# Five stage transitions of a two-block network, taken in two halves of the tokens

**Trace summary.** One profiled execution on the slowest core, in us unless ns is written; L12 is line 12 of the kernel. 1 busy time (PEld: TensorE's weight loads), 2 busy tenths in 40 slices (PEclk: granted clock), 3 DMA queues, 4 the chain that ended last, 5 costly groups with the idle time before them and its releaser, 6 DMA issues.

```text
span 2432.4 us, 29452 instructions
## 1 busy us (share of the span) xinstructions
PE 2309.2 (95%) x10264; PEld 1863.7 (77%) x10264; DVE 1401.7 (58%) x2060; ACT 866.9 (36%) x1158; POOL 162.7 (7%) x96
## 2 busy tenths in 40 slices
PE   7999999989999988999999988999998998999997
PEld 2788888768887867787778766888886886888885
DVE  4556866669999765664745547555425445333322
ACT  4533443245554332323223224443223223444321
POOL 0000000026673000000000000000000000000000
PEclk9999999999999999999999998999999999999998
DMA  6442214412334524232332324666432232333331
GB/s 267 130 138 70 70 57 156 147 63 93 103 94 158 174 69 129 70 128 87 103 121 70 104 71 127 192 190 195 155 95 73 92 104 69 98 98 94 98 95 52
DMA packets 72938, 273.73 MB, mean 113 GB/s; under 512 B 8096, under 2 KB 8480, under 8 KB 71456
## 3 DMA queue, kind: packets, MB, share of 16 engines
q1 hardware_dynamic: 53424, 199.74, 25.9%
q10 hardware_dynamic: 19440, 72.96, 9.4%
HBM read 270.57 MB, written 2.10 MB: 112 GB/s over the span
## 4 chain that ended last, share of the span: by engine, by line
PE 88%; DVE 6%; issue 3%; ACT 2%; DMA 1%; DVEq 0%; POOL 0%; SPq 0%; ACTq 0%
PE bank L416 83%; PE bank L729 1%; PE bank L826 1%; DVE rstd L464 1%; DVE rt L1820 1%; DVE hx_lo L472 1%; DVE tnorm L479 0%; PE bank L447 0%; DVE rv_lo L1861 0%; DMA ident<-in_ident 0%; PE bank L449 0%; DVE res L1787 0%; PE bank L625 0%; DVE rstd L1689 0%; DVE rt L1817 0%
## 5 line engine op out<-in xcount | busy, mean ns | idle before, releaser
L416 PE MATMUL bank<-hx_hi,w_hi 128*128 128x512 f32 x1792 | 711.1, 397 | 40.1 <-DVE hx_lo L472 35.0
L416 PE MATMUL bank<-hx_hi,w_lo 128*128 128x512 f32 x1792 | 704.0, 393 | 0.0
L416 PE MATMUL bank<-hx_lo,w_hi 128*128 128x512 f32 x1792 | 703.9, 393 | 0.0
L375 DVE TENSOR_TENSOR w_lo<-w_raw,w_hi 128x1024 fp32r<-128x1024 f32 x306 | 374.7, 1225 | 506.9 <-ACT w_hi L367 500.2
L367 ACT ACTIVATE w_hi<-w_raw 128x1024 fp32r<-128x1024 f32 x350 | 369.1, 1055 | 486.2 <-PE bank L416 445.7
L416 PEld LDWEIGHTS bank<-hx_hi,w_hi 128*128 128x128 f32 x1792 | 340.7, 190 | 116.6 <-issue 40.8
L416 PEld LDWEIGHTS bank<-hx_hi,w_lo 128*128 128x128 f32 x1792 | 339.9, 190 | 72.0
L416 PEld LDWEIGHTS bank<-hx_lo,w_hi 128*128 128x128 f32 x1792 | 340.6, 190 | 70.9 <-issue 0.9
L1749 DVE SCALAR_TENSOR_TENSOR bank<-zpad,cols,bank 128x512 f32<-128x512 f32 x352 | 233.8, 750 | 11.7 <-ACT bank L1325 11.6
L416 PE MATMUL bank<-hid_hi,w_hi 128*128 128x512 f32 x528 | 209.5, 397 | 1.5 <-POOL hid_lo L2005 1.5
L416 PE MATMUL bank<-hid_hi,w_lo 128*128 128x512 f32 x528 | 210.8, 399 | 0.0
(11 more groups left out here) (294 smaller groups left out, 2748.3 us busy)
## 6 DMA issues: line engine op xcount, KB each, us to landing
w_raw<-in_wstream SPq DMA_DIRECT2D x350, 512.0 KB, 3.6
ada_raw<-in_ada_nk ACTq DMA_DIRECT2D x128, 512.0 KB, 3.7
ada_w<-in_ada_kn SPq DMA_DIRECT2D x8, 1024.0 KB, 18.8
dec<-in_dec ACTq DMA_DIRECT2D x4, 960.0 KB, 4.7
x_tok<-in_x SPq DMA_DIRECT2D x1, 2048.0 KB, 8.7
out_x<-out_tok SPq DMA_DIRECT2D x4, 512.0 KB, 2.9
crow<-in_crow SPq DMA_DIRECT2D x3, 512.0 KB, 22.8
ctx_tok<-in_ctx SPq DMA_DIRECT2D x1, 1024.0 KB, 10.5
```

What stands on the lines that cost most here:

```text
L375: nc.vector.tensor_tensor(w_lo[nb.at % RING][:], w_raw[nb.at % RAW][:], w_hi[nb.at % RING][:].bitcast(F32), ALU.subtract).then_inc(lo_read ...
L416: ins = nc.tensor.matmul(out_ap, s, m, start=first and at == 0, stop=last and at == n - 1)
```

**Starting point.**

| what | before |
|---|---|
| median of 3 runs (lowest to highest) | 2432.79 us (2431.32 to 2433.99) |
| the profiled execution: its own time, its span | 2434.14 us, 2432.4 us |
| TensorE busy (matmul), share of the span | 2309.2 us, 95% |
| VectorE busy, ScalarE busy | 1401.7 us (58%), 866.9 us (36%) |
| reciprocal, 128x512 / 128x256 | 3.35 us / 1.70 to 1.75 us |
| root, 128x512 | 0.69 us |
| scaled tile (`tnorm`), 128x512 | 0.75 us |
| `hx_hi` 128x512 / `hc_hi` 128x256 | 0.73 us / 0.51 us |
| `hx_lo` 128x512 / `hc_lo` 128x256 | 0.75 us / 0.48 us |
| granted TensorE clock, 2034.2 to 2044.3 us (fifth transition) | 0.85 |
| granted TensorE clock, 2044.3 to 2047.9 us (first 9 matmuls after it) | 0.50 |
| granted TensorE clock, 2048.2 to 2057.0 us | 1.00 |

**Task.**

```python
D_MODEL, SEQ, CTX_LEN, D_FF, EPS = 1024, 512, 256, 2816, 1e-6

def first_block(x, ...):
    hx = modulate(rmsnorm(x, norm1_g), ...)
    ux = hx @ w_in
    ...
    yx = merge_branches(ux, hgrn_readout(ux, ox, hg_onorm_g), w_a, w_b, w_out)      # ends with (...) @ w_out
    x = x + mx[:, :, 2] * yx
    h2 = modulate(rmsnorm(x, norm2_g), mx[:, :, 3], mx[:, :, 4])                    # transition 1
    x = x + mx[:, :, 5] * conv_ffn(h2, ffn_up, conv_w, conv_b, ffn_down, rows, GRID_W)
    return rmsnorm(x, final_g)

def second_block(x, ...):
    hx, hc = x, ctx
    for i in range(2):
        ax = modulate_2(rms_norm(hx, norm_mix[i]), sh1, sc1)                        # transitions 2 and 4
        if i == 0:
            ac = modulate_2(rms_norm(hc, norm_mix[i]), csh1, csc1)
            yx, _ = retention_mixer(ax, ac, w_qkvg, w_o, row, col, False)
        else:
            yx = conv_mixer(ax, conv_w_in, conv_w, conv_w_out)
        hx = hx + g1 * yx
        fx = modulate_2(rms_norm(hx, norm_ffn[i]), sh2, sc2)                        # transitions 3 and 5
        hx = hx + g2 * swiglu(fx, ffn_w1[i], ffn_w3[i], ffn_w2[i])
    return rms_norm(hx, final_norm)

def rms_norm(x, gain):
    return x * lax.rsqrt(jnp.mean(x * x, axis=-1, keepdims=True) + EPS) * gain
```

**Patch.** At the five transitions every step runs twice, on tokens 0 to 255 and on tokens 256 to 511. The last output tile is computed as two accumulations of 256 columns in two banks: of its last eight weight tiles (four at retention's output) all of the first half comes before the second half. The first half's sums are issued inside the second half's matmuls. Residual add, square, root, reciprocal, scaling, high and low parts are 128x256 instructions, once per half. The next stage starts with three output tiles instead of two: for all eight feature tiles of the first half, then for the second half, with the second half's sums after the first half's second feature tile. In retention's first head the context's key products move behind both key tiles of the tokens. The first two steps of the up stage are peeled, because their third tile lies in another bank.

```diff
@@ -103,6 +103,9 @@
 def ends(lo, hi):
 
     return [m for m in range(18) if lo < KT * (m + 1) <= hi]
+
+
+HALF = [slice(0, L // 2), slice(L // 2, L)]
 
...
-            pe.wait_ge(nm.sq_ready, nm.tiles + KT)
+            pe.wait_ge(nm.sq_ready, nm.squares + KT)
             nc.tensor.matmul(dst_bank[:, :n], ones[:], nm.sq[(KT - 1) % 2][:, :n], start=False, stop=True)\
                 .then_inc(nm.mm, 1)
+
+        def half_sums_pe(pe, nm, h):
+
+            cut = HALF[h]
+            pe.wait_ge(nm.summed, nm.sums + KT - 2)
+            nc.tensor.matmul(bn[:, cut], ones[:], nm.std[:, cut], start=True, stop=False)
+            pe.wait_ge(nm.sq_ready, nm.squares + KT + h)
+            nc.tensor.matmul(bn[:, cut], ones[:], nm.sq[(KT - 1) % 2][:, cut], start=False, stop=True).then_inc(nm.mm, 1)
+
+        def last_tile_pe(pe, nm, dst, terms, both, sums_at):
+
+            def step(n, h):
+                b, t, hi, lo = terms[n]
+                if h == 0 and (n == 0 or t == 0):
+                    pe.wait_ge(lo_ready, b.count(1))
+                wh, wl = wtile(b, t)
+                return three((dst if h == 0 else bw[1])[:, HALF[h]], [(wh, wl, hi[:, HALF[h]], lo[:, HALF[h]])],
+                             n == 0, n == len(terms) - 1)
+
+            for n in range(both):
+                for h in range(2):
+                    ins = step(n, h)
+                if terms[n][1] == KT - 1:
+                    ins.then_inc(block_done, 1)
+            for n in range(both, len(terms)):
+                ins = step(n, 0)
+            ins.then_inc(half_done, 1)
+            for n in range(both, len(terms)):
+                ins = step(n, 1)
+                if terms[n][1] == KT - 1:
+                    ins.then_inc(block_done, 1)
+                if n == sums_at:
+                    half_sums_pe(pe, nm, 0)
+
+        def first_tiles_pe(pe, nm, jobs, beside=lambda k: None):
+
+            for b, _, _ in jobs:
+                pe.wait_ge(lo_ready, b.count(1))
+            for h in range(2):
+                for k in range(KT):
+                    pe.wait_ge(nm.lo, nm.tiles + KT * h + k + 1)
+                    for b, dst, ends in jobs:
+                        wh, wl = wtile(b, k)
+                        ins = three(dst[:, HALF[h]], [(wh, wl, hx_hi[:, k, HALF[h]], hx_lo[:, k, HALF[h]])],
+                                    k == 0, k == KT - 1)
+                        if ends and h == 1 and k == KT - 1:
+                            ins.then_inc(block_done, 1)
+                    if h == 0 and k == 1:
+                        half_sums_pe(pe, nm, 1)
+                        beside(k)
+
+        def transition_act(act, nm, job, shift, eps=eps_col, scale=None, extra=None):
+
+            def last_square(h):
+                nc.scalar.activation(nm.sq[(KT - 1) % 2][:, HALF[h]], res[:, KT - 1, HALF[h]], ACT.Square,
+                                     scale=1.0 if scale is None else scale[:, KT - 1:KT]).then_inc(nm.sq_ready, 1)
+
+            def root(h):
+                act.wait_ge(nm.mm, nm.once + h + 1)
+                nc.scalar.activation(nm.std[:, HALF[h]], bn[:, HALF[h]], ACT.Sqrt, scale=1.0 / D, bias=eps[:])\
+                    .then_inc(nm.root, 1)
+
+            def hi(j, h):
+                act.wait_ge(nm.scaled, nm.tiles + KT * h + j + 1)
+                nc.scalar.activation(hx_hi[:, j, HALF[h]], tnorm[j % 2][:, HALF[h]], ACT.Identity, bias=shift(j))\
+                    .then_inc(nm.hi, 1)
+
+            act.wait_ge(nm.summed, nm.sums + KT - 3)
+            act.wait_ge(half_added, nm.halved + 1)
+            last_square(0)
+            root(0)
+            for j in range(2):
+                hi(j, 0)
+            act.wait_ge(y_free, job + KT)
+            last_square(1)
+            if extra is not None:
+                square(act, extra, KT - 1, res)
+            for j in range(2, 5):
+                hi(j, 0)
+            root(1)
+            for j in range(5, KT):
+                hi(j, 0)
+            for j in range(KT):
+                hi(j, 1)
+
+        def last_half_dve(dve, nm, bank_a, gate):
+
+            dve.wait_ge(half_done, nm.halved + 1)
+            nc.vector.scalar_tensor_tensor(out=res[:, KT - 1, HALF[0]], in0=bank_a[:, HALF[0]], scalar=gate,
+                                           in1=res[:, KT - 1, HALF[0]], op0=ALU.mult, op1=ALU.add)\
+                .then_inc(half_added, 1)
+
+        def transition_dve(dve, nm, done, gate, gain, shift, late=lambda j: None):
+
+            def rec(h):
+                dve.wait_ge(nm.root, nm.once + h + 1)
+                nc.vector.reciprocal(nm.rstd[:, HALF[h]], nm.std[:, HALF[h]]).then_inc(nm.rec, 1)
+                dve.wait_ge(nm.rec, nm.once + h + 1)
+
+            def scaled(j, h):
+                if j >= 2:
+                    dve.wait_ge(nm.lo, nm.tiles + KT * h + j - 1)
+                nc.vector.scalar_tensor_tensor(out=tnorm[j % 2][:, HALF[h]], in0=res[:, j, HALF[h]], scalar=gain(j),
+                                               in1=nm.rstd[:, HALF[h]], op0=ALU.mult, op1=ALU.mult).then_inc(nm.scaled, 1)
+
+            def lo(j, h):
+                dve.wait_ge(nm.scaled, nm.tiles + KT * h + j + 1)
+                dve.wait_ge(nm.hi, nm.tiles + KT * h + j + 1)
+                nc.vector.scalar_tensor_tensor(out=hx_lo[:, j, HALF[h]], in0=tnorm[j % 2][:, HALF[h]], scalar=shift(j),
+                                               in1=hx_hi[:, j, HALF[h]].bitcast(F32), op0=ALU.add, op1=ALU.subtract)\
+                    .then_inc(nm.lo, 1)
+
+            rec(0)
+            scaled(0, 0)
+            scaled(1, 0)
+            dve.wait_ge(block_done, done)
+            nc.vector.scalar_tensor_tensor(out=res[:, KT - 1, HALF[1]], in0=bw[1][:, HALF[1]], scalar=gate,
+                                           in1=res[:, KT - 1, HALF[1]], op0=ALU.mult, op1=ALU.add).then_inc(y_free, 1)
+            lo(0, 0)
+            for j in range(2, 6):
+                scaled(j, 0)
+                late(j)
+                lo(j - 1, 0)
+            rec(1)
+            for j in range(6, KT):
+                scaled(j, 0)
+                lo(j - 1, 0)
+            lo(KT - 1, 0)
+            for j in range(KT):
+                scaled(j, 1)
+                if j >= 1:
+                    lo(j - 1, 1)
+            lo(KT - 1, 1)
+            dve.wait_ge(nm.lo, nm.tiles + 2 * KT)
 
         def norm_root(act, nm, n, src_bank, eps=eps_col):
             act.wait_ge(nm.mm, nm.once + 1)
...
-            pair_pe(pe, nm, [job(None, 0, kind) for kind in range(2)])
-            for kind in range(2):
-                block_pe(pe, *job(None, 1, kind))
+            first_tiles_pe(pe, nm, [(*job(None, u, kind), True) for u, kind in ((0, 0), (0, 1), (1, 0))])
+            block_pe(pe, *job(None, 1, 1))
             with pe.Fori(0, HT // 2 - 1) as i:
                 for u in (2, 3):
                     for kind in range(2):
                         block_pe(pe, *job(i, u, kind))
 
-        def square_pe(pe, first_block, jy, m_hi_, m_lo_, ready):
+        def square_pe(pe, first_block, jy, m_hi_, m_lo_, ready, nm):
...
             for j in range(KT):
                 b = Block(first_block + j)
                 dst = take_y(pe, jy + j)
+                if j == KT - 1:
+                    last_tile_pe(pe, nm, dst, [(b, k, m_hi_[:, k, :], m_lo_[:, k, :]) for k in range(KT)], 0, 3)
+                    continue
                 pe.wait_ge(lo_ready, b.count(1))
                 for k in range(KT):
                     if j == 0:
...
                 ins.then_inc(block_done, 1)
-            square_pe(pe, B_OUT, JY["out"], m_hi, m_lo, m_l)
-            norm_pe(pe, n2, L, bn)
+            square_pe(pe, B_OUT, JY["out"], m_hi, m_lo, m_l, n2)
 
             def up_job(i, u):
                 return Block(B_UP + u, i, 4), take_x(pe, JX["up"] + u, i, 4)
 
-            pair_pe(pe, n2, [up_job(None, u) for u in range(2)])
-            for u in (2, 3):
-                block_pe(pe, *up_job(None, u))
+            first_tiles_pe(pe, n2, [(*up_job(None, 0), True), (*up_job(None, 1), True), (Block(B_UP + 2), by[0], True)])
+            block_pe(pe, *up_job(None, 3))
             with pe.Fori(0, HT // 2 - 1) as i:
                 for u in range(4, 8):
...
 
             def head_pe(i):
                 b0, jx, jy, ob, oy = head_blocks(i)
+                def context_keys(n):
+                    b = Block(b0 + n, i, 16)
...
                     dst = take_y(pe, jy + n, i, 16) if n < 2 else bw[n - 2]
                     pe.wait_ge(lo_ready, b.count(1))
                     for k in range(KT):
                         wh, wl = wtile(b, k)
                         ins = three(dst[:], [(wh, wl, hx_hi[:, k, :], hx_lo[:, k, :])], k == 0, k == KT - 1)
-                    if n >= 2:
-                        dc = take_x(pe, jx + n - 2, i, 10)
-                        if i is None:
-                            pe.wait_ge(nmc.lo, nmc.tiles + KT)
-                        for k in range(KT):
```

(104 more changed lines are left out.)

71 lines of the change are left out of this document (35 added, 36 removed).

**Forecast.** TensorE was taken as the bound around the transitions, except in retention's first head (VectorE) and the up stage (hidden tiles). Terms 14 - 3 + 1 gave about 12 us gained: 2421 us, range 2409 to 2431.

**Effect.** Change in run time: -0.18%.

| what | before | after |
|---|---|---|
| median of 20 runs | 2432.02 us | 2427.74 us |
| ratio to before, 95% interval | | 0.9982 (0.9976 to 0.9988) |
| span of the profiled execution | 2432.4 us | 2423.0 us |
| TensorE busy (matmul) | 2309.2 us | 2313.3 us |
| VectorE busy | 1401.7 us | 1415.9 us |

A forecast was written before the change was run, and what follows sets the result against it.

The forecast's parts named there:

- 15 were counted: Gain forecast outside retention: 14 us for both SwiGLUs and the convolution mixer together, plus 1 us for the up stage.
- 10.1 us without work: TensorE's gap between two stages' matmuls at a transition before the change; about 3 us were to stay idle.
- 4.5 to 5 us gained in each of these three: Transitions into both SwiGLUs and the convolution mixer: each to cost about 7 us instead of about 11.9 us.
- The price of 256 columns: TensorE's 256-column matmuls start 0.122 us apart against 0.23 for 512; the extra ones cost about 1.7 us per transition.
- Some 200 extra instructions: Count of extra matmuls behind the cost of about 1.7 us in a transition's estimate.
- Half of the slow clock left: First matmuls behind a transition's idle stretch: half clock cost some 1.8 us before; perhaps half of that would stay.
- A held-back ring of weight blocks: Each transition waits for a fourth or fifth block, 3 us more than it saves: 2440 us; chance of slower 0.07.
- The up stage gains 0 to 2 us: Transition into the up stage: convolution's hidden tiles already set the end, first taps get little head start; 1 us summed.
- I expect 2 to 3 us lost there: First retention head: TensorE waits for VectorE's rotation, and VectorE's norm work is not shorter by halves; 3 us summed.

**Why the prediction was wrong: one transition gave back about twice what was counted.**

The main cause of the small gain is the transition into retention. Changed alone, it makes the kernel before slower by 6.8 us (ratio 1.0028, interval 1.0018 to 1.0038; 2440.39 against 2432.53 us); with it alone put back, the changed kernel is 12.9 us faster than before (ratio 0.9947, interval 0.9934 to 0.9961). Four transitions gain some 13 us, where 15 were counted. The fifth takes 5 to 7 us of them back, where 3 were counted, and 4.3 us are left (7.3 us in a second set of runs).

Point by point:

- **That TensorE bounds the transitions into both SwiGLUs and into the convolution mixer, and that its 10.1 us without work shrink to about 3 us: right.** It idles 2.7 to 2.8 us ahead of the first tiles in the second SwiGLU and the convolution mixer, and 3.8 us in the first SwiGLU.
- **4.5 to 5 us gained in each of these three: right for the convolution mixer (4.8 us between fixed matmuls of the two profiles), too much for the SwiGLUs (3.5 and 3.1 us).** What the two SwiGLUs lack is the wait of the point on the ring of weight blocks below: with that wait removed the two gain 5.0 and 4.7 us.
- **The price of 256 columns, 0.122 us each: right.** The 256-column matmuls of the first tiles start 0.12 us apart, 144 of them in place of 72 at about 0.23 us. "Some 200 extra instructions" is the number of half-width ones, though: there are 572 extra matmuls in five transitions.
- **Half of the slow clock left: mis-sized.** About 0.9 us per transition were counted. With 22 matmuls put into the idle stretches of the three transitions the granted clock stays at 1.00, and against the changed kernel's profile the three stretches are 2.7, 1.6 and 1.5 us shorter (4.9 us together by the ratios 0.9950 and 0.9970, whose intervals overlap). In two of the three that is nearly all of the 1.8 us that were counted for the slow clock before, and in the first SwiGLU it is more. The slow stretch of the fifth transition is shorter than before (it began at 2032.9 us and ended at 2036.3 us; before, 2041.2 and 2048.1 us), but before, its first part lay in idle time. The convolution mixer still reached what was counted for it, so another of its terms was counted too high; which one was not followed up.
- **A held-back ring of weight blocks was named as the way to a slower kernel, and left out of the sum: it belonged in it, in smaller size.** In the transitions into both SwiGLUs TensorE waits 1.24 us for the fourth block's low part. Before, a third tile of 5.5 us came between; now three tiles end together and the fourth is next. With its high part made earlier both waits are gone (ratio 0.9953), and the two stretches are 1.5 us shorter each. ScalarE spends 1.28 us of that time on a table load ahead of a copy in the loop's first step. The load stood there before the change too, and it was removed together with the late start, so its own share is not shown. The Trainium skill, in "ScalarE activation tables: per-element evaluation and per-set limits", section "Table sets in the compiler and the runtime", says that such loads are placed per block; the trace agrees, since the same copy runs straight behind a root in the retention stage without one (root at 912.32 us, copy at 912.90 us), and behind the loop's head with one (2049.03 us, 1.28 us).
- **The up stage gains 0 to 2 us because its hidden tiles set the end: its size is right, by the profile.** From the first matmul of the output projection to the first of the down projection it takes 296.6 instead of 298.0 us, and the wait behind the last hidden low part is 1.5 us in both. The first taps start no earlier, seen from the same matmul (72.0 and 71.6 us behind it), and TensorE waits 2.7 us for ScalarE to read a bank (0.7 us before). This transition was not measured alone.
- **"I expect 2 to 3 us lost there", at the transition into retention: the step that failed.** It counted VectorE's norm work alone. That VectorE, which is on the path there, would have to wait for TensorE was put at nothing. The norm work came out near what was counted: 256-column instructions cost VectorE 0.485 us where 512 columns cost 0.75. The instructions of the changed kernel that write the scaled tile and the reciprocal (ns, lowest, median, highest):

```profile
L560 DVE SCALAR_TENSOR_TENSOR tnorm<-res,mod_a,rstd x80: 476/485/486, 501.5 to 2047.2; 128x256 f32<-128x256 f32 x80
...
L554 DVE RECIPROCAL rstd<-std x10: 1747/1753/1755, 499.7 to 2036.7; 128x256 f32<-128x256 f32 x10
L620 DVE SCALAR_TENSOR_TENSOR tnorm<-res,mod_a,rstd x8: 747/752/755, 54.3 to 63.9; 128x512 f32<-128x512 f32 x8
...
L605 DVE RECIPROCAL rstd<-std x2: 3352/3352/3352, 41.3 to 2403.6; 128x512 f32<-128x512 f32 x2
```

Two halves of the reciprocal take 3.51 us, one whole 3.35: it nearly halves. The scaling does not: two halves take 0.97 us, one whole tile 0.75 us. The Trainium skill, in "VectorE: DVE Perf Modes", section "The TRN2 errata — SBUF-src ops pay a fixed extra latency per instruction", says that many small tiles pay the fixed latency each; the trace agrees, with 0.22 us more for the scaling and 0.15 us more for the reciprocal.

What came on top is seen from a point that all kernels share, the first matmul of the down projection's last tile (us behind it):

| | before | changed kernel | this transition changed alone | changed kernel, two first tiles |
|---|---|---|---|---|
| VectorE's norm work ends (the context's too) | 43.2 | 45.5 | 47.0 | 46.5 |
| VectorE's wait for the context's keys | none | 2.7 | 2.7 | none |
| TensorE's first matmul that needs the rotation | 62.7 | 67.7 | 69.2 | 66.0 |

The norm work ends 2.3 us later in the changed kernel, as counted. In the two other kernels it ends 3.3 to 3.8 us later. There the granted clock fell to 0.50 in the first tiles (from 890.3 us on), and VectorE waited 2.8 to 3.4 us instead of 1.9 us for sums that TensorE makes among those tiles. How the 2.3 us divide between VectorE's halved instructions and the last output tile by halves (17.16 us from its first to its last matmul instead of 15.17 us) was not separated.

The other part, 2.7 us, is the step that was missing. The fourth block's split stands behind all of VectorE's norm work, the context's eight tiles included, so TensorE, done with three tiles early, waits 8.2 us for it. TensorE had time to spare there, as it waited for the rotation in both kernels. But the context's keys were moved behind this block, the block then ran at the lower clock level (granted 0.50, 1.2 GHz), and VectorE's own chain waited 2.74 us for the keys. With two first tiles and the keys behind each key tile neither wait is there, and the rotation is needed 3.3 us later than before instead of 5.0.

What stays open: how much of the difference between 4.3 and 7.3 us in the two sets of runs is chance. How the good transitions share their 13 us is read from profiles only (1.4 us into the up stage, 3.5 and 3.1 us into the SwiGLUs, 4.8 us into the convolution mixer).

**What to carry to other kernels.**

Cutting a chain in two paid here where the engine that idled, TensorE, set the end (3 to 5 us at each of three transitions). Where the engine that does the cut work set the end, each half paid its fixed cost again and the kernel got slower (6.8 us, VectorE at the transition into retention). So ask at every place for itself what waits last there, and leave out of such a change the one place where another engine's chain is the path. When a change moves a product further back in one engine's order, ask who waits for it: the context's keys cost 2.7 us that way. When several tiles are made to end together, look at who prepares the tile that comes next, and put that preparation inside the work rather than behind it.

**What the runs showed of the hardware.**

Behind an idle stretch of 2.8 us, ahead of the second SwiGLU, the granted clock fell from 1.00 (2.4 GHz) to about 0.5 (1.2 GHz), and it fell only when TensorE had gone back to work: 1.00 from 2031.4 to 2032.8 us, 0.52 from 2032.8 to 2036.2 us. 22 matmuls into an unused bank in that stretch kept it at 1.00 throughout. Such a stretch does not always end this way. Ahead of retention, behind 2.7 us without work, the clock stayed at 1.00 in one profile of the changed kernel (883.9 to 909.8 us) and fell in another of the same kernel (0.51 from 886.2 to 889.6 us). In the wait of 8.2 us it fell while TensorE still stood idle (0.50 from 909.9 us, work again from 915.36 us).
